# A routed-expert layer: the spread of the gates eight rows later with 32 V rows inside it, pieces of a load, and the last norms shared among engines

**Profile.** The page is one execution under the profiler, slowest core; times in us unless marked ns, Lnnn a source line. Parts: engine busy times, 40 slices in busy tenths (PEclk is TensorE's granted clock), DMA queues, the critical chain, the costliest instruction groups (busy, mean ns, idle before and its releaser), DMA issues.

```text
span 1525.6 us, 16229 instructions
## 1 busy us (share of the span) xinstructions
PE 1392.8 (91%) x5291; PEld 934.9 (61%) x5291; DVE 1175.4 (77%) x2275; ACT 272.4 (18%) x639; POOL 681.9 (45%) x578
## 2 busy tenths in 40 slices
PE   2999999989999999999999936878999996999992
PEld 2487867745568888888888835654444442444440
DVE  4653637587899999999999879997776766676678
ACT  1421111011111212121212115772000000000001
POOL 1006003236665555554545663203756564656650
PEclk8899999989999999999999977999999998999996
DMA  9956016479999999999999995305999999999992
GB/s 348 408 210 221 20 50 207 139 250 371 370 328 383 348 383 383 367 396 377 378 386 373 398 374 160 99 29 212 408 409 409 409 406 406 402 409 405 397 400 114
DMA packets 143081, 478.30 MB, mean 314 GB/s; under 512 B 15083, under 2 KB 35093, under 8 KB 138901
## 3 DMA queue, kind: packets, MB, share of 16 engines
q0 software_dynamic: 75648, 274.24, 47.5%
q1 hardware_dynamic: 63494, 198.85, 34.0%
q10 hardware_dynamic: 3856, 4.19, 0.8%
HBM read 468.83 MB, written 8.39 MB: 313 GB/s over the span
## 4 chain that ended last, share of the span: by engine, by line
DVE 41%; DMA 23%; PE 19%; issue 8%; DVEq 6%; POOL 4%; ACT 0%; POOLq 0%
DMA rings<-in_peer_v,idx 21%; DVE yf L1163 11%; PE pa L1359 8%; DVE rings L1139 6%; POOL rings L535 3%; DVEq L1094 3%; PE pb L1484 3%; DVE temps L1195 2%; DVE hT L1198 2%; DVE big L1210 2%; PE pb L1359 1%; DVE temps L1063 1%; DVE temps L1066 1%; DVE temps L1104 1%; DMA rings<-in_peer_u,idx 1%
## 5 line engine op out<-in xcount | busy, mean ns | idle before, releaser
L535 POOL DMA_INDIRECT rings<-in_peer_v,idx x256 | 303.3, 1185 | 408.8 <-DVE yf L1163 312.1
L535 POOL DMA_INDIRECT rings<-in_peer_u,idx x256 | 308.0, 1203 | 275.4 <-DVE temps L1139 112.9
L1139 DVE CUSTOM_DVE_ANT_0 rings<-rings,h2f 128x1024 f32<-128x1024 f32 x256 | 320.5, 1256 | 78.6 <-DMA rings<-in_peer_u,idx 77.8
L1163 DVE SCALAR_TENSOR_TENSOR yf<-rings,temps,yf 128x1024 f32<-128x1024 f32 x238 | 307.5, 1292 | 88.3 <-DMA rings<-in_peer_v,idx 84.8
L1676 PE MATMUL pa<-rings,big 128*128 128x512 f32 x256 | 122.3, 601 | 13.9 <-DMA rings<-in_peer_v 13.1
L1359 PE MATMUL pa<-hT,big 128*128 128x256 f32 (+2 forms) x528 | 131.7, 405 | 0.0
L1676 PE MATMUL pb<-rings,big 128*128 128x512 f32 x256 | 120.7, 594 | 0.0
L1676 PE MATMUL pa<-hT,big 128*128 128x512 f32 x256 | 120.3, 592 | 0.0
L1676 PE MATMUL pb<-hT,big 128*128 128x512 f32 x256 | 120.3, 593 | 0.0
L1359 PEld LDWEIGHTS pa<-hT,big 128*128 128x128 f32 (+1 forms) x528 | 98.0, 188 | 29.8 <-issue 17.3
L1631 PE MATMUL pa<-hT,rings 128*128 128x256 f32 x512 | 113.1, 379 | 0.0
(11 more groups left out here) (226 smaller groups left out, 1605.0 us busy)
## 6 DMA issues: line engine op xcount, KB each, us to landing
rings<-in_peer_ut SPq DMA_DIRECT2D x64, 512.0 KB, 6.8
hT<-in_peer_ut SPq DMA_DIRECT2D x64, 512.0 KB, 6.8
rings<-in_peer_v SPq DMA_DIRECT2D x64, 512.0 KB, 6.8
hT<-in_peer_v SPq DMA_DIRECT2D x64, 512.0 KB, 6.7
big<-in_w_mod SPq DMA_DIRECT2D x24, 1024.0 KB, 10.6
big<-in_w_in SPq DMA_DIRECT2D x16, 1024.0 KB, 6.8
big<-in_wq_tiles SPq DMA_DIRECT2D x8, 1024.0 KB, 8.2
big<-in_w_out SPq DMA_DIRECT2D x1, 4096.0 KB, 16.7
```

The lines of the kernel that those rows point to most:

```text
L535: pool.indirect_dma_start(ring, None, table[:, :], bass.IndirectOffsetOnAxis(ap=idx_col, axis=0)).then_inc(landed, 16)
L1139: nc.vector.tensor_tensor_reduce(out=u, in0=u, in1=h2f[:, n % 2, :], scale=1.0, scalar=0.0, op0=ALU.mult, op1=ALU.add, accum_out=dots[:, n ...
L1163: nc.vector.scalar_tensor_tensor(out=y, in0=v, scalar=coef, in1=y, op0=ALU.mult, op1=ALU.add).then_inc(s_vu, 1)
```

**Starting point.**

| | before |
|---|---|
| median of three runs | 1530.61 us (1528.69 to 1533.42) |
| the profiled execution, its own time | 1527.3 us |
| its span in the profile | 1525.6 us |
| PE busy | 1392.8 us (91%) |
| DVE busy | 1175.4 us (77%) |
| ACT busy | 272.4 us (18%) |
| POOL busy | 681.9 us (45%) |
| granted TensorE clock, mean | 0.966 |
| bytes moved | 478.30 MB, mean 314 GB/s |

**Reference program.**

```python
def _peer(h, peer_wq, peer_subkeys, peer_u, peer_v):
    ...                      # idx, gate: 8 heads x 16 chosen experts for each token
    def block(args):
        tb, ib, gb = args
        u = peer_u[ib]
        a = jax.nn.gelu(jnp.einsum('thkd,td->thk', u, tb), approximate=False)
        vv = peer_v[ib]
        return jnp.einsum('thk,thkd->td', gb * a, vv)
    ...
# x2 = LN(alpha * x1 + (1 + gate2) * PEER(h2))
y_ffn = _peer(h2, peer_wq, peer_subkeys, peer_u, peer_v)
x = _layernorm(alpha * x + (1.0 + gate2) * y_ffn, ln2_g, ln2_b)
```

**Modification.** The spread moves from row 152 (the middle of the tenth group) to row 160 (its end). The V rows that TensorE weighs inside it are 32 (128 to 159) and no longer 16 (128 to 143), about one half row in each round, the even group into one PSUM tensor and the odd one into another; VectorE adds both to its sums. The load of x1 and of three parameter tiles, 3.5 MB issued together at block 64 of the V stream, becomes seven loads of 512 KB, four blocks apart. The last eight V rows are weighed by TensorE after the V stream, into a PSUM tensor that VectorE adds. The norms are taken in the order of blocks 0, 2, 3, 1, with a scratch tile each; the last scale and shift is GpSimd's for the first three and VectorE's for the last.

```diff
+TAIL_T = 8
...
-        ln2t = [big[:, 7168:8192], big[:, 8192:9216]]
+        ln2t = [big[:, 7168 + D * i:7168 + D * (i + 1)] for i in range(NB)]
+        tail_diag = big[:, 7168 + NB * D:7168 + NB * D + TAIL_T * P].rearrange("p (s n) -> p s n", s=TAIL_T)
...
+        LAST_T = TOPK * NF - TAIL_T
+        ln2_order = [0, 2, 3, 1]
...
-        SPREAD_AT = TOPK * 9 + 8
-        BY_TENSOR = range(SPREAD_AT - LAG, SPREAD_AT - TOPK // 2)
-        row_half_at = {2 + 3 * k + half: (row, half) for k, row in enumerate(BY_TENSOR) for half in range(2)}
-        WITHIN = BY_TENSOR[0] // TOPK
+        SPREAD_AT = TOPK * 10
+        BY_TENSOR = range(SPREAD_AT - TOPK * 2, SPREAD_AT)
+        HALVES_IN = DT // 4 - 2
+        row_halves = {}
+        for k in range(2 * len(BY_TENSOR)):
+            row_halves.setdefault(1 + k * HALVES_IN // (2 * len(BY_TENSOR)), []).append((BY_TENSOR[k // 2], k % 2))
+        first_of = [min(r for r in BY_TENSOR if r // TOPK % 2 == b) for b in range(2)]
+        last_of = [max(r for r in BY_TENSOR if r // TOPK % 2 == b) for b in range(2)]
+        LATE = BY_TENSOR[-1] // TOPK
...
-                if i == NKEYS + 64:
-                    sp.dma_start(x1r[:, :, :], x1_d.rearrange("b p d -> p b d")).then_inc(s_tail, 16)
+                for b in range(NB):
+                    if i == NKEYS + 64 + 4 * b:
+                        sp.dma_start(x1r[:, b, :], x1_d[b]).then_inc(s_tail, 16)
+                if i == NKEYS + 80:
                     sp.dma_start(gate2r, gate2_d).then_inc(s_tail, 16)
+                if i == NKEYS + 84:
                     sp.dma_start(ln2g, ln2_g.partition_broadcast(P)).then_inc(s_tail, 16)
+                if i == NKEYS + 88:
                     sp.dma_start(ln2b, ln2_b.partition_broadcast(P)).then_inc(s_tail, 16)
-            for b in range(NB):
+            for p_, b in enumerate(ln2_order):
                 for half in range(2):
                     cols = slice(D // 2 * half, D // 2 * (half + 1))
-                    sp.wait_ge(s_fin, 2 * b + half + 1)
+                    if p_ < NB - 1:
+                        sp.wait_ge(s_finp, 2 * p_ + half + 1)
+                    else:
+                        sp.wait_ge(s_fin, half + 1)
                     sp.dma_start(out[0, b * P:(b + 1) * P, cols], x1r[:, b, cols]).then_inc(s_out, 16)
...
-                    pool.wait_ge(s_vu, row - RU - RV + 1)
+                    if row - RU - RV < LAST_T:
+                        pool.wait_ge(s_vu, row - RU - RV + 1)
+                    else:
+                        pool.wait_ge(s_vp, row - RU - RV - LAST_T + 1)
...
                 if row == SPREAD_AT + RU - 1:
-                    for v_row in range(row - LAG, BY_TENSOR[-1] + 1):
+                    for v_row in BY_TENSOR[RV:]:
                         gather_v(*divmod(v_row, TOPK))
-                elif row >= LAG and not SPREAD_AT + RU <= row <= BY_TENSOR[-1] + LAG:
+                elif row >= LAG and row - LAG not in BY_TENSOR[RV:]:
                     gather_v(*divmod(row - LAG, TOPK))
                 if 3 <= n <= 5 and s % 4 == 1:
                     x1(*divmod(4 * (n - 3) + s // 4, 3))
+            for p_, b in enumerate(ln2_order[:-1]):
+                pool.wait_ge(s_nm, p_ + 1)
+                for half in range(2):
+                    cols = slice(D // 2 * half, D // 2 * (half + 1))
+                    times(ln2t[p_][:, cols], ln2t[p_][:, cols], ln2g[:, cols])
+                    pool.drain()
+                    plus(x1r[:, b, cols], ln2t[p_][:, cols], ln2b[:, cols]).then_inc(s_finp, 1)
...
+            bundle(LATE)
...
-                if i == 3 and row_half_at.get(q + 1, (0, 1))[1] == 0:
-                    row = row_half_at[q + 1][0]
+                for row, half in row_halves.get(q + 1, []) if i == 3 else []:
+                    if half == 1:
+                        continue
+                    if row == TOPK * LATE:
+                        act.wait_ge(s_w8, 2)
...
+            for n in range(LATE + 1, NF):
                 bundle(n)
-            for b in range(NB):
-                act.wait_ge(s_lv, NB + b + 1)
-                nc.scalar.activation(stds[:, b % 2:b % 2 + 1], mvs[:, b % 2, 1:2], ACT.Sqrt).then_inc(s_ls, 1)
-                act.wait_ge(s_lr, b + 1)
-                nc.scalar.activation(ln2t[b % 2], ln2t[b % 2], ACT.Identity, bias=shifts[:, b % 2:b % 2 + 1],
-                                     scale=rstds[:, b % 2:b % 2 + 1]).then_inc(s_nm, 1)
+            act.wait_ge(s_wl, 1)
+            act.wait_ge(s_blk, NKEYS + 64)
+            for k in range(TAIL_T):
+                n, s = divmod(LAST_T + k, TOPK)
+                nc.scalar.activation(tail_diag[:, k, :], ident[:, :], ACT.Identity, bias=0.0,
+                                     scale=expof[:, n % 4, s:s + 1]).then_inc(s_dt, 1)
+            for p_ in range(NB):
+                act.wait_ge(s_lv, NB + p_ + 1)
+                nc.scalar.activation(stds[:, p_:p_ + 1], mvs[:, p_, 1:2], ACT.Sqrt).then_inc(s_ls, 1)
+                act.wait_ge(s_lr, p_ + 1)
+                nc.scalar.activation(ln2t[p_], ln2t[p_], ACT.Identity, bias=shifts[:, p_:p_ + 1],
+                                     scale=rstds[:, p_:p_ + 1]).then_inc(s_nm, 1)
...
-                        if row % TOPK == 0:
+                        if row % TOPK == 0 and row // TOPK < NF - 1:
                             weights(row // TOPK)
                         weigh(row // TOPK, row % TOPK)
...
-                        weights(WITHIN)
+                        weights(LATE - 1)
                         nc.vector.nop(nofuse=True).then_inc(s_w8, 1)
-                    if q == DT // 4 - 6:
-                        add_rows(WITHIN % 2, BY_TENSOR[-1] + 1)
+                    if q == 2:
+                        weights(LATE)
+                        nc.vector.nop(nofuse=True).then_inc(s_w8, 1)
+                    if q == DT // 4 - 20:
+                        add_rows(1 - LATE % 2, TOPK * LATE)
+                    if q == DT // 4:
+                        add_rows(LATE % 2, BY_TENSOR[-1] + 1)
...
-            def normalise2(b, y):
-                ln_t, i = ln2t[b % 2], b % 2
+            def normalise2(p_, y):
+                b, ln_t = ln2_order[p_], ln2t[p_]
...
+            weights(NF - 1)
+            nc.vector.nop(nofuse=True).then_inc(s_wl, 1)
             group(NF, 0, LAG % TOPK)
-            dve.wait_ge(s_tail, 64)
+            dve.wait_ge(s_tail, 16 * (NB + 3))
             normalise2(0, yf[:, 0, :])
-            group(NF, LAG % TOPK)
-            group(NF + 1, 0, LAG % TOPK)
-            finish(0)
-            normalise2(1, yf[:, 1, :])
+            group(NF, LAG % TOPK, TOPK + LAG - TOPK - TAIL_T)
             dve.wait_ge(s_blk, 2 * NKEYS)
-            normalise2(2, pa[:, :])
-            finish(1)
-            normalise2(3, pb[:, :])
-            finish(2)
+            normalise2(1, pa[:, :])
+            normalise2(2, pb[:, :])
+            dve.wait_ge(s_vp, TAIL_T)
+            nc.vector.tensor_tensor(yf[:, 1, :], yf[:, 1, :], pc[:, :], ALU.add)
+            normalise2(3, yf[:, 1, :])
             finish(3)
...
-                                      start=row == BY_TENSOR[0], stop=row == BY_TENSOR[-1])
+                                      start=row == first_of[n % 2], stop=row == last_of[n % 2])
...
-                if t % 4 == 3 and q in row_half_at:
-                    weigh_row(*row_half_at[q])
-            pe.wait_ge(s_ya, 1)
+                if t % 4 == 3:
+                    for row, half in row_halves.get(q, []):
+                        weigh_row(row, half)
+            pe.wait_ge(s_ya, 2)
             pe.wait_ge(s_wm, DT // 4)
             for i in range(NKEYS):
                 m = NKEYS + i
@@ -1679,6 +1729,16 @@
                                               start=i == 0, stop=i == NKEYS - 1)
                 mm.then_inc(s_blk, 1)
+            for k in range(TAIL_T):
+                v, landed, times = v_slot(LAST_T + k)
+                pe.wait_ge(s_dt, k + 1)
+                pe.wait_ge(landed, 16 * times)
+                for half in range(2):
+                    cols = slice(512 * half, 512 * (half + 1))
+                    mm = nc.tensor.matmul(pc[:, cols], tail_diag[:, k, :], v[:, cols], start=k == 0,
+                                          stop=k == TAIL_T - 1)
+                mm.then_inc(s_vp, 1)
```

More of the change, by code:

```diff
@@ L81, in build @@
         yf = sb("yf", [P, 2, D])
-        temps = sb("temps", [P, 2480])
+        temps = sb("temps", [P, 2496])
         ident = sb("ident", [P, P])
@@ L145, in small @@
             at[0] += n
-            assert at[0] <= 2480
+            assert at[0] <= 2496
             if dt is not F32:
@@ L174, in build @@
         stats = small([2, 6])
-        mvs, stds, rstds, shifts = small([2, 2]), small([2]), small([2]), small([2])
+        mvs, stds, rstds, shifts = small([4, 2]), small([4]), small([4]), small([4])
         mv, std, rstd = mvs[:, 0, :], stds[:, 0:1], rstds[:, 0:1]
@@ L276, in build @@
```

(30 more changed lines are left out.)

**Forecast.** The prediction took VectorE until the spread is over, then TensorE's V stream and a tail, to set the end. The stream starts 14.5 us later, loses 13, the tail 2: about zero, so 1529.5 us, 1521 to 1539.

**Outcome.** Change in run time: +0.3%.

The changed kernel takes 1536.05 us (median of 14 runs, 1532.66 to 1540.03); beside it the kernel before takes 1531.7 us (14 runs). The ratio is 1.003, 95% interval 1.002 to 1.0041: slower by 0.3%, and clear of the noise. The profiled execution of the changed kernel took 1534.59 us, with a span of 1532.9 us.

A forecast was written before the change was run, and what follows sets the result against it.

The forecast's parts named there:

- eight more dot products: Before the spread: eight added dot products at an estimated 1.6 us each put the V stream 12.5 us later.
- 2 us of extras: Inside the spread: a second set of weights and a second sum to add cost 2 us.
- the stream: TensorE's V stream loses its one wait, 13.1 us, taken to come from the 3.5 MB load at block 64: minus 13.
- the tail: Behind the V stream: TensorE's eight rows, an addition, a norm and the store take 27 us, minus 2.
- the gathered rows: Beside the V stream: gathered rows wait on transfers but have slack, and the stream ends after them.
- The spread: Inside the spread: the loop keeps 1.8 us a round with a half row on TensorE in each; extras cost 2 us.
- The fear that TensorE would stretch each round by 0.15 us: Slower side, in the spread: TensorE cannot keep 1.8 us a round, which adds 10 us and gives 1540 us.
- The sum: Whole kernel: 14.5 - 13 - 2, about zero; what is taken out behind the spread is mostly paid ahead of it.

**Why the prediction was wrong.**

The prediction said: eight more dot products and 2 us of extras put the V stream 14.5 us later, the stream loses a wait and is 13 us shorter, the tail is 2 us shorter, in all about zero with a shade to the fast side, 1529.5 us. (Eight times its 1.6 us are 12.8 and not 12.5, and its terms, -0.5 us, give 1530.1 from the 1530.61 us it knew; the last 0.6 us has no term.) The kernel became 0.3% slower, 1536.05 against 1531.7 us. Three steps failed: the price of the eight dot products was too low, the tail grew where it was to shrink, and the gathered rows had no slack.

**The main cause of the measured outcome is the move of the spread.** With the load in pieces, the eight last rows on TensorE and the shared norms kept, and only the spread put back at row 152 with 16 V rows inside it, the kernel took 1524.88 us, 0.43% less than the kernel before; with the move it takes 1536.05 us. The move puts eight dot products in series ahead of a stage that TensorE cannot start without, 15.7 us, and 2.5 us into the spread. It returns 8.3 us in the tail: fewer gathers stand beside the stream, and the last V rows have landed when TensorE wants them, where without the move it waits 5.5 us for the first of the eight and takes 16.9 us and not 13.9 for them. The rest of its relief lands in a VectorE that then stands idle for 36.1 us before the stream ends. By the medians the move costs 11.2 us net. The two traces by themselves show less, 7.6 us from the start of the U stream on (+13.4 up to the spread, +2.5, 0 and -8.3): the profiled execution without the move was the slowest of its five, 1527.74 us, and its rows up to row 152, the same code, took 2.3 us longer.

**The eight dot products: mis-sized.** The prediction took 12.5 us, 1.6 us each, from four gathers in flight that land 4.5 us after their issue. Measured were 15.7 us, 1.96 us each, and 15.9 and 16.4 us in the traces of two other kernels with the move. The dot products alone are 1.2 us each; the trace has 5.7 us of waits for U rows among them, 4.2 us of it in one place, where GpSimd had a V gather in front of the U gather in its order and stood 3.2 us for VectorE to free that V slot. Four rows in flight was true of the slots, but not of the one engine that issues the gathers.

**The spread: right.** The prediction said that rounds of 1.8 us would hold with a half V row in each, plus 2 us for a second set of weights and a second addition. In the trace of the change VectorE starts a round each 1.80 us (955.53, 957.33, 959.13 us for the same instruction), and the spread grew by 2.5 us. The fear that TensorE would stretch each round by 0.15 us did not come true.

**The stream: nearly the right size, and wrong in that its end was to set the kernel's.** It became 15.5 us shorter against 13 said, 13.1 us of it the wait. Most of the rest is the lowered clock behind the wait, in the kernel before:

```profile
1261.41 1.88 PE L1676 MATMUL pa<-rings,big 128*128 128x512 f32 x4
1263.13 1.88 PE L1676 MATMUL pb<-rings,big 128*128 128x512 f32 x4
1278.12 3.78 PE L1676 MATMUL pa<-rings,big 128*128 128x512 f32 x4 [13.11 <-DMA rings<-in_peer_v]
1281.69 2.20 PE L1676 MATMUL pb<-rings,big 128*128 128x512 f32 x4
1283.73 1.88 PE L1676 MATMUL pa<-hT,big 128*128 128x512 f32 x4
```

A group of four matmuls usually starts 1.72 us after the one before it. From the start of the first group behind the wait to the next it took 3.57 us, and 2.04 us from there to the third, together 2.2 us more. TensorE had stood idle for 13.1 us, and its granted clock was 0.50 (1.2 GHz, the lower level) from 1270 to 1282 us and 1.00 again from 1284 us. After the change it was 1.00 through the stream. That the 3.5 MB in one piece made the wait is shown: in the kernel before with only the move added it stayed, at 13.9 us, and with only that load cut in pieces it was gone.

But the prediction also said that the gathered rows have slack, so that the end follows the stream. In the kernel before they had none. Its last V row was weighed at 1496.5 us and the stream ended at 1496.8 us:

```profile
1489.69 6.84 DVE L1163 SCALAR_TENSOR_TENSOR yf<-rings,temps,yf 128x1024 f32<-128x1024 f32 x5 [1.28 <-DMA rings<-in_peer_v,idx]
...
1496.45 0.68 DVE L1240 TENSOR_TENSOR big<-big 128x512 f32<-128x512 f32 x1
```

With only the load cut in pieces TensorE's stream was 15.5 us shorter and the kernel still slower, 1538.2 us, since VectorE weighed gathered rows until 19 us after the stream. Alone, the pieces gain nothing. Together with the eight V rows given to TensorE after the stream and the new order and sharing of the norms they make the whole 0.43% faster than before; what each of these others gives by itself was not run, and the sharing with GpSimd is no gain (below). The 24 rows of the move, dearly paid ahead of the spread, are more than was needed.

Why the gathered side ends later when the stream no longer waits is argued, not isolated. The 16 DMA engines are full through most of the stage in both traces (a share of 1.01 to 1.03, some 400 to 410 GB/s), so a stream that runs ahead takes its bytes earlier and the gathers get theirs later. As an estimate: behind the place of the wait the stream in pieces is 15.5 us ahead at equal time, about 4.5 blocks at 3.43 us a block, 2.4 MB, 5.8 us of transfers at 409 GB/s. The last 16 V rows begin 430.5 us into the stage before and 436.9 us into it with the load in pieces, 6.4 us later.

**The tail: missed by 3.1 us.** The prediction put 27 us, 2 less than before, and left out that GpSimd works on SBUF while VectorE takes the last norm. The tail was 30.1 us. Three of VectorE's operations there took 2.15, 2.13 and 1.80 us where they usually take 1.23, 1.23 and 0.68, 2.9 us in all. With GpSimd's part given back to VectorE they took 1.23, 1.23 and 0.68 us, the tail 28.5 us, and the whole kernel 1533.8 us by the median, a gain of 2.2 us that is likely and not settled. With the spread put back and GpSimd's part kept, the same three took 1.87, 2.13 and 1.80 us; that kernel with GpSimd's part given to VectorE was not run. GpSimd's work fell just there because its queue held the V gather of row 255, which waited 36.5 us for TensorE's first row after the stream: the block that was normalised long before could not be finished by GpSimd until 1506 us.

**The sum.** The forecast terms were +12.5, +2, -13, -2; the measured ones +15.9, +2.5, -15.5, +1.3. Two errors of more than 3 us each, in the dots and in the tail, were only in part made good by the stream, and a forecast near zero turned into +4.2 us.

**What to carry to other kernels.**

When one engine's wait is removed, look at once for the other chain that ended at the same time: here the removal of a 13 us wait gained nothing alone, and the kernel became 0.43% faster with it, eight rows moved off VectorE and the norms reordered. Work moved off an engine is worth what that engine is late by, no more: here the move left VectorE idle for 36.1 us. What it costs in front of a stage that another engine cannot start without is paid in full, here 15.7 us. And a queue that issues two kinds of transfers in program order makes the one wait for the other's free slot (3.2 us here), so the price of "a few more" is read from the queue, not from the engine that uses the data.

**What the runs showed of the hardware.**

VectorE and GpSimd slowed each other only in pairs of a certain kind. In the timeline of the change:

```profile
1511.10 1.29 DVE L1272 BATCH_NORM_STATS2 temps<-big 128x6 f32<-128x512 f32 x2
1511.17 1.28 POOL L624 TENSOR_TENSOR big<-big 128x512 f32<-128x512 f32 x1 [3.63 <-issue]
...
1516.45 1.27 POOL L624 TENSOR_TENSOR big<-big 128x512 f32<-128x512 f32 x1
1516.57 1.22 DVE L1343 TENSOR_TENSOR yf<-yf,pc 128x1024 f32<-128x1024 f32 x1 [2.95 <-PE pc L1738]
1517.67 1.26 POOL L621 TENSOR_TENSOR big<-big 128x512 f32<-128x512 f32 x1
...
1517.86 2.15 DVE L1266 TENSOR_TENSOR big<-yf,big 128x1024 f32<-128x1024 f32 x1
1519.08 2.06 POOL L624 TENSOR_TENSOR big<-big 128x512 f32<-128x512 f32 x1
1520.09 2.13 DVE L1268 SCALAR_TENSOR_TENSOR big<-big 128x1024 f32<-128x1024 f32 x1
1521.10 2.24 POOL L621 TENSOR_TENSOR big<-big 128x512 f32<-128x512 f32 x1
1522.29 1.29 DVE L1272 BATCH_NORM_STATS2 temps<-big 128x6 f32<-128x512 f32 x2
```

Beside the same kind of GpSimd instruction, VectorE's statistics (one input) kept 1.29 us for two and its addition with one input in PSUM kept 1.22 us. Only those with both inputs in SBUF grew, to 2.15, 2.13 and 1.80 us, and GpSimd's own grew from 1.27 to 2.06 and 2.24 us beside them. The Trainium skill states in SBUF — State Buffer, "Who interferes with whom", that a VectorE instruction with two SBUF inputs contends with a GpSimd instruction that reads SBUF, and that one with at most one SBUF input outside the two-port modes does not. The trace agrees with both. The same section calls the shared pair of ports an exclusive lock. The trace fits that too: the instructions end in turn, GpSimd's at 1518.9, VectorE's at 1520.0, GpSimd's at 1521.1, VectorE's at 1522.2 and GpSimd's at 1523.3 us, each 1.1 us after the other engine's, though each had started before the other's end.

A gather of 512 KB whose row VectorE was waiting for had landed 5.6 us after the start of its issue (929.10 to 934.67 us), in a stretch from 900 to 940 us that moved 304 GB/s in the mean: longer than the 4.5 us that the prediction had read from one pair of rows.
